# Convolution block of a two-layer kernel: the first output weights split within the last chunk, waits per chunk, and the closing norm by halves

**Trace summary.** One profiled execution on the slowest core, in us unless ns is written; L12 is line 12 of the kernel. 1 busy time (PEld: TensorE's weight loads), 2 busy tenths in 40 slices (PEclk: granted clock), 3 DMA queues, 4 the chain that ended last, 5 costly groups with the idle time before them and its releaser, 6 DMA issues. The chain is left out here.

```text
span 4416.1 us, 131760 instructions
## 1 busy us (share of the span) xinstructions
PE 4128.5 (93%) x58346; PEld 3176.2 (72%) x58346; DVE 2300.1 (52%) x5425; ACT 1287.6 (29%) x3028; POOL 198.9 (5%) x260
## 2 busy tenths in 40 slices
PE   6999999999999999999797999999997899975799
PEld 5888888888888888888676888788874565334664
DVE  4555655565555655555412455344524555679932
ACT  2223323332233323232311333222311223313441
POOL 1000000010000000000000000000000000000000
PEclk9999999999999999999898999999998998796899
DMA  2222222222322222222331333333321111000010
GB/s 75 88 74 66 81 80 66 81 71 66 91 70 77 75 65 75 77 66 82 92 85 44 109 95 90 86 100 95 93 73 29 34 31 46 0 5 1 1 48 38
DMA packets 520413, 289.55 MB, mean 66 GB/s; under 512 B 30256, under 2 KB 509728, under 8 KB 519904
## 3 DMA queue, kind: packets, MB, share of 16 engines
q1 hardware_dynamic: 519904, 281.88, 22.0%
HBM read 267.55 MB, written 12.58 MB: 63 GB/s over the span
## 5 line engine op out<-in xcount | busy, mean ns | idle before, releaser
L344 PE MATMUL a_bank<-a_lerps,a_wt 128*128 128x256 f32 x4096 | 1037.9, 394 | 3.0 <-DVE a_lerps L815 3.0
L344 PEld LDWEIGHTS a_bank<-a_lerps,a_wt 128*128 128x128 f32 x4096 | 731.8, 189 | 128.1 <-issue 21.5
L1208 PE MATMUL b_bank<-b_hR,b_wR 128*128 128x512 f32 x1024 | 399.9, 390 | 15.5 <-DVE b_wL L1213 15.5
L1208 PE MATMUL b_bank<-b_hL,b_wR 128*128 128x512 f32 x1024 | 399.6, 390 | 0.0
L1208 PE MATMUL b_bank<-b_hR,b_wL 128*128 128x512 f32 x1024 | 399.4, 390 | 0.0
L931 DVE TENSOR_TENSOR a_iv_X<-a_bank,a_iv_X 128x256 f32<-128x256 f32 x256 | 108.7, 425 | 414.1 <-PE a_bank L448 414.1
L1213 DVE TENSOR_TENSOR b_wL<-b_w,b_wR 128x1024 fp32r<-128x1024 f32 (+1 forms) x144 | 192.5, 1341 | 116.7 <-ACT b_wR L1296 103.8
L692 ACT ACTIVATE a_iv<-a_bank 128x512 f32<-128x512 f32 x192 | 114.6, 597 | 418.8 <-PE a_bank L454 266.3
L1208 PEld LDWEIGHTS b_bank<-b_hR,b_wR 128*128 128x128 f32 x1024 | 193.0, 188 | 56.2 <-issue 16.1
L1208 PEld LDWEIGHTS b_bank<-b_hR,b_wL 128*128 128x128 f32 x1024 | 192.9, 188 | 40.5
L1208 PEld LDWEIGHTS b_bank<-b_hL,b_wR 128*128 128x128 f32 x1024 | 192.9, 188 | 39.9
(11 more groups left out here) (451 smaller groups left out, 7985.6 us busy)
## 6 DMA issues: line engine op xcount, KB each, us to landing
a_wt<-in_a_w_in SPq DMA_DIRECT2D x256, 512.0 KB, 4.2
b_w<-in_b_w_in SPq DMA_DIRECT2D x128, 512.0 KB, 4.0
b_w<-in_b_w_out SPq DMA_DIRECT2D x16, 1024.0 KB, 5.6
rwkv_out<-a_ybuf SPq DMA_DIRECT2D x64, 128.0 KB, 5.8
m_w<-in_a_w_out SPq DMA_DIRECT2D x16, 512.0 KB, 4.0
s_wp<-in_w_in SPq DMA_DIRECT2D x12, 512.0 KB, 4.0
a_xtok<-in_x SPq DMA_DIRECT2D x4, 1024.0 KB, 6.9
m_two<-rwkv_out SPq DMA_DIRECT2D x16, 256.0 KB, 3.0
```

Of the source, the lines that this page charges most:

```text
L344: r = mm(o, wt[:, j, c, :], src[:, c, :], start=(c == 0), stop=(c == ND - 1))
L1208: m = nc.tensor.matmul(o, a, b, start=(first and i == 0), stop=(last and i == 2))
```

**Timings so far.**

| what | value |
|---|---|
| time, median of 3 runs | 4415.37 us (4414.47 to 4415.41) |
| profiled execution | 4417.93 us, span 4416.1 us, mean granted TensorE clock 0.958 |
| TensorE (PE) busy | 4128.5 us (93%) |
| VectorE (DVE) busy | 2300.1 us (52%) |
| ScalarE (ACT) busy | 1287.6 us (29%) |
| products of the convolution block (L1208) | 2427.7 to 3324.5 us of the span |

**Task.**

```python
def rms_norm(x, g):
    x32 = x.astype(jnp.float32)
    y = x32 * lax.rsqrt(jnp.mean(x32 * x32, axis=-1, keepdims=True) + RMS_EPS)
    return (y * g.astype(jnp.float32)).astype(x.dtype)

def short_conv_mix(h, w_in, conv_w, w_out):
    z = h @ w_in                          # 1024 tokens x 1024 -> 4 x 2048
    c, b, u, g = jnp.split(z, 4, axis=-1)
    cu = c * u
    conv = lax.conv_general_dilated(
        cu, conv_w[:, None, :].astype(cu.dtype), window_strides=(1,),
        padding=[(CONV_WIDTH - 1, 0)], dimension_numbers=('NWC', 'WIO', 'NWC'),
        feature_group_count=D_INNER)      # 3 taps
    y = b * conv * jax.nn.silu(g)
    return y @ w_out                      # 2048 -> 1024
...
    x = x + short_conv_mix(rms_norm(x, b_norm), ...)
    x = rms_norm(x, final_norm)
```

**Patch.** It has five parts. In the last chunk of each half, ScalarE rounds the first output weights and VectorE takes their rest, where other chunks treat the next chunk's weights. The first output product waits for `y` chunk by chunk. Slots 0 and 1 of the next half are loaded and rounded once the second to last output product is done with them, and slots 2 and 3 after the last. The closing norm is taken by halves: squares and their products with ones stand between the output products of the second half, and the first half is scaled ahead of the last addition. The reciprocal of the second half of the norm ahead of the block moves from the block before into this one, behind the first weights. The output products are written out in TensorE's program, where before they were a loop of four passes.

```diff
--- before.py
+++ after.py
@@ -1159,9 +1159,8 @@
                 v.wait_ge(s["sq_used"], ND)
                 for h in range(NHALF):
                     nc.vector.tensor_scalar(rs[:, tokens(h)], wide[h][:, :], 1.0 / D, RMS_EPS, ALU.mult, ALU.add).then_inc(s["ms"], 1)
-                for h in range(NHALF):
-                    v.wait_ge(s["rms"], h + 1)
-                    nc.vector.reciprocal(rs[:, tokens(h)], rs[:, tokens(h)])
+                v.wait_ge(s["rms"], 1)
+                nc.vector.reciprocal(rs[:, tokens(0)], rs[:, tokens(0)])
         s.give_back()
 
 
@@ -1212,28 +1211,8 @@
 
             return eng.tensor_tensor(l, x, rounded.bitcast(F32), ALU.subtract)
 
-        def norm_pe(pe, tag):
-
-            for c in range(ND):
-                pe.wait_ge(s["sq" + tag], c + 1)
-                for h in range(NHALF):
-                    m = nc.tensor.matmul(wide[:, tokens(h)], base["ones"][:, :], sq[c % 2][:, tokens(h)], start=(c == 0), stop=(c == ND - 1))
-                m.then_inc(s["sq_used" + tag], 1)
-
-        def norm_act(act, tag):
-            for c in range(ND):
-                if c >= 2:
-                    act.wait_ge(s["sq_used" + tag], c - 1)
-                nc.scalar.activation(sq[c % 2][:, :], xT[:, c, :], ACT.Square).then_inc(s["sq" + tag], 1)
-            act.wait_ge(s["ms" + tag], 1)
-            nc.scalar.activation(rs[:, :], rs[:, :], ACT.Sqrt).then_inc(s["rms" + tag], 1)
-
-        def norm_dve(v, tag):
-            v.wait_ge(s["sq_used" + tag], ND)
-            nc.vector.tensor_scalar(rs[:, :], wide[:, :], 1.0 / D, RMS_EPS, ALU.mult, ALU.add).then_inc(s["ms" + tag], 1)
-            v.wait_ge(s["rms" + tag], 1)
-            nc.vector.reciprocal(rs[:, :], rs[:, :]).then_inc(s["rs" + tag], 1)
-            v.wait_ge(s["rs" + tag], 1)
+        def square_of(h, c):
+            return sq[h][:, tokens(c % 2)]
 
         with nc.Block() as block:
             @block.sync
@@ -1245,7 +1224,7 @@
                     with sp.Fori(0, NF) as f:
                         for i, j in enumerate(order):
 
-                            sp.wait_ge(s["woL"], h * ND + 2)
+                            sp.wait_ge(s["woL"], h * ND + (1 if i < 2 else 2))
                             sp.wait_ge(s[f"wL{i}"], f + (h * NF + 1))
                             sp.dma_start(w[:, i, :, :], w_in[:, :, bass.ds(f * P + j * DI, P)]).then_inc(s[f"w{i}"], 16)
                     with sp.Fori(0, ND // 2) as j:
@@ -1257,6 +1236,11 @@
 
             @block.tensor
             def _(pe):
+                def squares(h, c):
+
+                    pe.wait_ge(s[f"sq{h}"], c + 1)
+                    nc.tensor.matmul(wide[:, tokens(h)], base["ones"][:, :], square_of(h, c), start=(c == 0), stop=(c == ND - 1)).then_inc(s[f"sq_used{h}"], 1)
+
                 pe.wait_ge(s["rows"], 48)
                 nc.tensor.transpose(bank[0][:, 0:nrow], rows[0:nrow, :], base["ident"][0:nrow, 0:nrow]).then_inc(s["cols"], 1)
 
@@ -1272,15 +1256,22 @@
                                 pe.wait_ge(s["hL"], h * ND + c + 1)
                                 m = three(bank[i][:, :], wR[:, i, c, :], wL[:, i, c, :], hR[:, c, :], hL[:, c, :], c == 0, c == ND - 1)
                             m.then_inc(s[f"p{i}"], 1)
-                    with pe.Fori(0, ND // 2) as j:
-                        for i in range(2):
-                            pe.wait_ge(s["woL"], j * 2 + (h * ND + i + 3))
-                            pe.wait_ge(s["xadd"], j * 2 + (h * ND + i + 1))
-                            pe.wait_ge(s["yL"], (h + 1) * NF + 1)
-                            for c in range(NF):
-                                m = three(bank[4 + i][:, :], woR[i][:, c, :], woL[i][:, c, :], yR[:, c, :], yL[:, c, :], c == 0, c == NF - 1)
-                            m.then_inc(s["pout"], 1)
-                norm_pe(pe, "2")
+                    for n in range(ND):
+                        i = n % 2
+                        pe.wait_ge(s["woL"], h * ND + n + 3)
+                        pe.wait_ge(s["xadd"], h * ND + n + 1)
+                        for c in range(NF):
+                            if n == 0:
+                                pe.wait_ge(s["yL"], h * NF + c + 2)
+                            m = three(bank[4 + i][:, :], woR[i][:, c, :], woL[i][:, c, :], yR[:, c, :], yL[:, c, :], c == 0, c == NF - 1)
+                        m.then_inc(s["pout"], 1)
+                        if h and n < ND // 2:
+                            squares(0, 2 * n)
+                            squares(0, 2 * n + 1)
+                        if h and n >= 2:
+                            squares(1, n - 2)
+                squares(1, ND - 2)
+                squares(1, ND - 1)
 
             @block.scalar
             def _(act):
@@ -1292,7 +1283,7 @@
                 def round_weights(h, f, i):
                     act.wait_ge(s[f"w{i}"], f * 16 + (16 * h * NF + 16))
                     act.wait_ge(s[f"p{i}"], f + (h * NF + 1))
-                    act.wait_ge(s["pout"], h * ND + 2)
+                    act.wait_ge(s["pout"], h * ND + (1 if i < 2 else 2))
                     nc.scalar.activation(wR[:, i, :, :], w[:, i, :, :], ACT.Copy).then_inc(s[f"wR{i}"], 1)
 
                 def chunk(h, f, more):
@@ -1308,6 +1299,8 @@
                     if more:
                         round_weights(h, f + 1, 1)
                         round_weights(h, f + 1, 2)
+                    else:
+                        round_out(h, 0, 0)
                     act.wait_ge(s["p3"], n + 2)
                     act.wait_ge(s["y"], n + 1)
                     nc.scalar.activation(th[:, :], bank[3][:, :], ACT.Tanh, scale=0.5).then_inc(s["th"], 1)
@@ -1324,6 +1317,16 @@
                     act.wait_ge(s["pout"], j * 2 + (h * ND + i + 1))
                     nc.scalar.activation(woR[i], wo[i], ACT.Copy).then_inc(s["woR"], 1)
 
+                def square(h, c):
+                    act.wait_ge(s["xadd"], ND + 2 + (c + 1 if h else 0))
+                    if c >= 2:
+                        act.wait_ge(s[f"sq_used{h}"], c - 1)
+                    nc.scalar.activation(square_of(h, c), xT[:, c, tokens(h)], ACT.Square).then_inc(s[f"sq{h}"], 1)
+
+                def root(h):
+                    act.wait_ge(s[f"ms{h}"], 1)
+                    nc.scalar.activation(rs[:, tokens(h)], rs[:, tokens(h)], ACT.Sqrt).then_inc(s[f"rms{h}"], 1)
+
                 for c in range(ND):
                     round_h(0, c)
                 for h in range(NHALF):
@@ -1335,11 +1338,20 @@
 
                     for j in range(ND // 2):
                         for i in range(2):
-                            round_out(h, j, i)
+                            if j or i:
+                                round_out(h, j, i)
                             if h + 1 < NHALF:
                                 round_h(h + 1, 2 * j + i)
-                act.wait_ge(s["xadd"], NHALF * ND + 2)
-                norm_act(act, "2")
+                            if h and j < 2:
+                                square(0, 4 * j + 2 * i)
+                                square(0, 4 * j + 2 * i + 1)
+                            if h and j:
+                                square(1, 2 * j + i - 2)
+                            if h and j == ND // 2 - 1 and i == 0:
+                                root(0)
+                square(1, ND - 2)
+                square(1, ND - 1)
+                root(1)
 
             @block.gpsimd
             def _(pool):
@@ -1397,6 +1409,8 @@
                         stt(acc[:, :], cu[:, q:q + HALF], tap[:, q:q + 1], acc[:, :], ALU.mult, ALU.add).then_inc(s[f"tap{q}"], 1)
                     if more:
                         low_weights(h, f + 1, 1)
+                    else:
+                        low_out(h, 0, 0)
                     v.wait_ge(s["tap2"], n + 1)
                     v.wait_ge(s["p2"], n + 2)
                     tt(acc[:, :], bank[2][:, :], acc[:, :], ALU.mult).then_inc(s["out2"], 1)
@@ -1426,25 +1440,48 @@
                     if c:
                         low_h(0, c - 1)
                 low_h(0, ND - 1)
+                def mean_square(h):
+                    v.wait_ge(s[f"sq_used{h}"], ND)
+                    ts(rs[:, tokens(h)], wide[:, tokens(h)], 1.0 / D, RMS_EPS, ALU.mult, ALU.add).then_inc(s[f"ms{h}"], 1)
+
+                def scaled(h):
+                    v.wait_ge(s[f"rms{h}"], 1)
+                    nc.vector.reciprocal(rs[:, tokens(h)], rs[:, tokens(h)]).then_inc(s["rs"], 1)
+                    v.wait_ge(s["rs"], h + 2)
+                    for c in range(ND):
+                        m = stt(xT[:, c, tokens(h)], xT[:, c, tokens(h)], cols[:, ND + c:ND + c + 1], rs[:, tokens(h)], ALU.mult, ALU.mult)
+                    return m
+
+                for i in range(4):
+                    low_weights(0, 0, i)
+                nc.vector.reciprocal(rs[:, tokens(1)], rs[:, tokens(1)]).then_inc(s["rs"], 1)
                 for h in range(NHALF):
-                    for i in range(4):
```

(19 more changed lines are left out.)

**Predicted.** TensorE was taken to set the convolution block's pace, losing time only at seams and in the closing norm. Gains of 23 (seams), 8 (norm) and 3 (reciprocal) made 34 us, less 1 allowed for stalls: 4382 us, range 4376 to 4389.

**Outcome.** The kernel now needs 0.85% less time.

The changed kernel takes 4376.98 us, the median of six runs (4374.29 to 4380.42), and the kernel before, timed beside it, 4414.85 us (4411.1 to 4415.41). The ratio is 0.9915 with a 95% interval from 0.9903 to 0.9928: 37.9 us faster. The profiled execution has a span of 4372.7 us and a mean granted clock of 0.964.

A forecast was written before the change was run, and what follows sets the result against it.

The forecast's parts named there:

- Seams: Convolution block, three TensorE waits between chunks and output products: all taken off with the half-pace matmuls behind them, 23 us.
- the slow matmuls: Behind each seam's wait, matmuls take 0.63 instead of 0.39 us: some 2 us lost each, about 1.4 after the short one.
- the short wait: TensorE's 2.7 us wait ahead of the second half's chunks, with about 1.4 us lost behind it: 4.1 us off.
- The closing norm: Block's end: 34.5 us becomes 26, 12.2 of products with ones in the output stage and 14 behind; gain 8 us.
- The half scalings: Closing norm, behind the last addition: eight half scalings remain, some 6 us, from 9.66 for whole ones.
- The moved reciprocal: Half a reciprocal moved out of the block before takes 3.3 us from the way to the barrier.
- An allowance of 1 us for written-out code: Written-out output products may stall at the seams: 1 us taken off the summed gain.
- The way to the other side: Second half's output products: ScalarE and VectorE work in one order holds each up by 6 us, 4426 us; slower: chance 0.02.

**Why the prediction was right.**

The change made the kernel 37.9 us faster (ratio 0.9915 [0.9903, 0.9928]). The main cause is that TensorE no longer stands still between the chunks and the output products. It waited three times there, 7.6, 2.7 and 7.6 us, and ran at half pace for 3 to 5 us after each wait; in the changed kernel the matmuls follow each other at 0.23 us across all three seams. With the weights of the first output product prepared late again, and nothing else undone, 18.8 us of the gain were gone; with only the wait for the whole of `y` put back, 15.8.

- **Seams, forecast 23 us.** The forecast added the three waits (17.9) and about 5.4 us for the slow matmuls. The trace shows 20.7 us in the stretches that contain the waits, and another 2.5 in the second half's output stage, which no longer begins at half pace (89.3 us before, where the 383 steps of 0.2267 us from its first matmul to its last take 86.8). That is 23.2. It would have been some 1.5 more: at the block's start, where the wait of 12.8 us stays, TensorE ran at half pace for 6.1 us in the changed kernel's profiled execution and for 3.1 in the other. Behind the short wait the forecast put the loss at 1.4 us from a row that shows only the first matmul; there were 3.3 us at half pace, about 1.6 lost. The seam at the second half's chunks was not undone by itself: its 4.85 us rest on the two traces.
- **The slow matmuls belong to the waits.** This rested on their place in the trace alone. With the wait for the whole of `y` put back, two waits of 4.9 us brought 5.1 and 6.1 us of matmuls that took 0.63 us instead of 0.39; with late weights put back, two of 7.4 us brought 4.75 and 3.4 us of them. With the three waits gone the granted clock is 1.00 over the 534 us from the first output product to the last, where it was 0.97 to 0.99. Where matmuls took 0.63 us the granted clock was 0.50 (2785.24 to 2789.21 us in the kernel before), and where they took 0.39 us behind that it was 1.00 (2789.48 to 2874.06): the engine's levels of 1.2 and 2.4 GHz. The Trainium skill, in "TensorE: Matmul & The Clock Gate", Part 1 ("The HAM clock gate"), says that the half-rate clock is the resting state and that activity releases it; this trace agrees, with 0.50 right behind the wait and 1.00 from 2789.48 us on. The same part says that the number of slow matmuls differs from run to run; the 6.1 and 3.1 us at the block's start agree.
- **The closing norm, forecast 8 us, brought 10.** The forecast took 34.5 us of norm down to 14 and counted 14 products with ones, 12.2 us, into the output stage. The stretch behind the last matmul fell from 36.1 to 14.6 us, 21.5 less; and the output stage grew by 11.5 (98.3 less 86.8), not 12.2, since 13 products stand ahead of the last matmul and three behind it, where the forecast had two. The half scalings took 5.4 us where some 6 was allowed. With the norm taken whole again 12.3 us were gone by the times; in that trace the output stage and the norm took 11.7 us longer, of which 1.7 are products with ones at a granted clock of 0.50, which the kernel before did not show there. The norm's products were not saved; what was saved is that VectorE's 8.7 us for the first half runs under the last output product: that work alone, put behind the last addition, cost 6.9 us by the times and 6.5 by the traces.
- **The moved reciprocal, forecast 3.3 us.** It took 3.35 us ahead of the barrier and runs now behind the first weights, where VectorE has time; the way from the last copy to the first product is 3.19 us shorter. In the four kernels with another part undone, which keep the reciprocal moved, that way took 24.8 to 26.2 us, against 29.4 before. It was not undone by itself.
- **An allowance of 1 us for written-out code** that might stall at the seams was not needed: the first output product follows the chunk loop at 0.23 us, and the written-out products follow each other without a break. Nor does writing them out show a gain of its own: in the loop of the kernel before, too, the matmuls follow each other at 0.23 us, save for the waits and the half pace behind them.
- **The way to the other side** was that squares, splits and additions in one order would hold up the second half's output products by 6 us each (eight times 6 on top of 4382 is 4430, where it named 4426). TensorE was busy for all of the 98.5 us of that stage. VectorE comes closest in the last product, where it is done 2.4 us before the last addition.

The forecast of 4382 us was 5 us above the measured 4377, and its range, 4376 to 4389, holds it 1 us inside its lower end. Two of the 5 us are the norm, one is the allowance, 1.5 lie between the profiled stretches (36.4 us saved) and the medians (37.9), which is less than the interval's width, and the rest is rounding.

**What to carry to other kernels.**

Price a wait of TensorE with the slow matmuls that follow it: here waits of 4.9 us cost 7.4 to 7.9 and waits of 7.4 us about 9.5. Where two inputs of a product come late, look at both: with either of them put back, the seam was lost nearly whole (15.8 and 18.8 us). Sums that must stay on TensorE may be moved between products at full cost and still pay, if what they release, here 8.7 us of VectorE work, then runs under a product.

**What the runs showed of the hardware that was not expected.**

The length of the half pace does not follow the length of the wait: 5.1 and 6.1 us behind 4.9 us of waiting, 4.75 and 3.4 behind 7.4, and from 3.1 to 6.1 behind the same 12.8 in six executions. After the wait of 2.7 us in the kernel before, matmuls first ran at full pace for 1.1 us (from 2877.13 to 2878.20 us) and only then for 3.3 us at half (to 2881.53). A wait of 1.87 us ahead of the closing norm's products with ones was followed by a granted clock of 1.00 in the kernel before (3326.40 to 3340.30 us) and, in the kernel with only the norm put back whole, by one of 0.50 for 3.4 us, which cost 1.7.
